# A three-block kernel on one core: group sums moved between projections, attention outputs copied out of their bank, the first low part moved

### Which function is being tuned?

```python
# state-space mixer: 32 heads in 4 groups
proj = xn @ in_w                                   # z, xbc, dt
y = y_diag + y_off + xs * d_skip                   # per head
yg = (y * silu(z)).reshape(b, s, G, SSD_D_INNER // G)
yg = rmsnorm(yg, 1.0).reshape(b, s, SSD_D_INNER) * norm_g
return yg @ out_w
...
# differential attention: 8 heads, two softmaxes each
o = (softmax(q1 @ k1) - lam * softmax(q2 @ k2)) @ v
o = rmsnorm(o, subln_g) * (1 - lambda_init)
return o @ out_w
```

### Which lines change?

It has three parts. In the scan, a group's sum is now one of the steps of the table: the first two sums stand between the two projections or output steps of their place, the third in front of its pair; the roots and the group norms follow the same order, the splits for the output steps come one head earlier, and GpSimd adds up the last tile of a group without first gating the next tile. In attention, ScalarE copies each head's output out of bank 3 before it squares it; the scaled output is made from the copy, TensorE's next product with the values waits for the square and no longer for the scaled output, and VectorE makes the scaled output after the second of the two attention items of a head. At the start, VectorE forms the low part of the first weight tile in front of the norm.

```diff
-GROUP_SUM_AT = {11: 0, 18: 1, 27: 2}
+GROUP_SUM_AT = {11: (0, 1), 17: (1, 1), 27: (2, 0)}
+
+def core_steps():
+    steps = {at: [(what, 2 * n), (what, 2 * n + 1)] for at, what, n in CORE_FILL}
+    for at, (g, behind) in GROUP_SUM_AT.items():
+        steps[at].insert(behind, ("sum", g))
+    return steps
+
+CORE_STEPS = core_steps()
...
 # TensorE, in the loop over the heads of the scan
-                    for at, what, n in CORE_FILL:
...
-                    if h in GROUP_SUM_AT:
-                        group_sum(GROUP_SUM_AT[h])
+                    for what, k in CORE_STEPS.get(h, ()):
+                        if what == "z":
+                            m = CONV_TILES + k
+                            project([UNIT_OF["w_ssd_in", m]], [ring(("in", m))[:, 0:S]])
+                        elif what == "out":
+                            if k == 0:
+                                accumulators("ssd")
+                            out_step(UNIT_OF["w_ssd_out", k], k, k % GU_SLOTS, k == 0)
+                        else:
+                            group_sum(k)
                     head_y(h)
...
 # ScalarE and VectorE, in the same loop
-                    for at, what, n in CORE_FILL:
-                        if at == h + 1 and what == "out":
-                            out_split(2 * n)
-                            out_split(2 * n + 1)
+                    for what, k in CORE_STEPS.get(h + 2, ()):
+                        if what == "out":
+                            out_split(k)
...
-                    if h - 1 in GROUP_SUM_AT:
-                        group_norm(GROUP_SUM_AT[h - 1])
...
+                    for what, k in CORE_STEPS.get(h, ()):
+                        if what == "z":
+                            ahead(UNIT_OF["w_ssd_in", CONV_TILES + k] + LEAD)
+                            z_tile(k)
+                        elif what == "out":
+                            ahead(UNIT_OF["w_ssd_out", k] + LEAD)
+                        else:
+                            group_norm(k)
...
 # GpSimd
             for k in range(XS_TILES):
                 gated(k)
-                if k:
+                if k % GT:
                     group_add(k - 1)
-            group_add(XS_TILES - 1)
+                if k % GT == GT - 1:
+                    group_add(k)
...
 # attention: TensorE, ScalarE, VectorE
                     if h:
-                        pe.wait_ge(sem("ao"), h)
+                        pe.wait_ge(sem("aosq"), h)
                     mm(bank[3][:, 0:S], v_sb[:, h * P:(h + 1) * P], a_p[h % 2][:, 0:S], True, False)
...
                     if h >= 2:
                         act.wait_ge(sem("aosum"), h - 1)
+                        act.wait_ge(sem("ao"), h - 1)
+                    act.activation(o_raw[h % 2], bank[3][:, 0:S], ACT.Copy).then_inc(sem("araw"), 1)
                     act.activation(o_sq[h % 2], bank[3][:, 0:S], ACT.Square).then_inc(sem("aosq"), 1)
...
-                    dve.scalar_tensor_tensor(o_out[h % 2], bank[3][:, 0:S], small[:, 3:4], o_rs[h % 2],
+                    dve.wait_ge(sem("araw"), h + 1)
+                    dve.scalar_tensor_tensor(o_out[h % 2], o_raw[h % 2], small[:, 3:4], o_rs[h % 2],
                                              ALU.mult, ALU.mult).then_inc(sem("ao"), 1)
...
                     scaled(h)
+                    attn_items(fills[1], fills[1] + 1)
                     if h >= 3:
                         out_split(h - 3)
                     if h >= 2:
                         out_full(h - 2)
-                    attn_items(fills[1], fills[1] + 1)
...
 # VectorE, first norm
                 dve.wait_ge(sem("params"), 16)
+                ahead(0)
                 norm(N_MIX0, lambda k: par("mix_g", k))
                 ahead(LEAD)
```

More of the change, by code:

```diff
@@ L339, in ring_order @@
             yield ("dec", h + AHEAD), ("exp", 2 * (h + AHEAD) + 1)
-        for at, what, n in CORE_FILL:
[L341 to L344, removed]
+        for what, n in CORE_STEPS.get(h, ()):
+            if what == "z":
+                yield ("in", CONV_TILES + n), ("z", n + 1)
+            if (what, n) == ("out", 0):
                 yield "free", "ssd"
                 yield "banks", (0, 1, 2, 3)
-        if h in GROUP_SUM_AT:
-            yield ("gsum", GROUP_SUM_AT[h]), ("gms", 2 * GROUP_SUM_AT[h] + 1)
+            if what == "sum":
+                yield ("gsum", n), ("gms", 2 * n + 1)
         if h % 2 == 0:
@@ L534, in build_program @@
         a_e, a_p, a_n = r.slots(2, 4 * S), r.slots(2, 3 * P), r.slots(2, 8)
-        o_sq, o_rs, o_out = r.slots(2, S), r.slots(2, S), r.slots(2, S)
+        o_sq, o_rs, o_out, o_raw = r.slots(2, S), r.slots(2, S), r.slots(2, S), r.slots(2, S)
         cos_sb, sin_sb, pos_f, ang, kk_f = (alibi[:, i * S:(i + 1) * S] for i in range(5))
```

### Where does the old version spend its time?

The page is one execution under the profiler, slowest core; times in us unless marked ns, Lnnn a source line. Parts: engine busy times, 40 slices in busy tenths (PEclk is TensorE's granted clock), DMA queues, the critical chain, the costliest instruction groups (busy, mean ns, idle before and its releaser), DMA issues.

```text
span 1138.2 us, 21392 instructions
## 1 busy us (share of the span) xinstructions
PE 1052.4 (92%) x8373; PEld 991.5 (87%) x8373; DVE 849.0 (75%) x1745; ACT 680.3 (60%) x1329; POOL 71.8 (6%) x92
## 2 busy tenths in 40 slices
PE   4999989699999999988899999998999998999996
PEld 3999867598999999877798999998988887898885
DVE  5998767668998897765658998887656666746664
ACT  5667664557555556665557655555647664647662
POOL 0000112212000001110103000000000001000001
PEclk9999989999999999998899999999999999999998
DMA  7454323236877764433235887765334324434300
GB/s 312 146 203 168 121 75 111 75 112 241 293 291 267 259 223 149 151 110 111 75 112 208 343 316 271 265 214 182 113 112 149 109 78 153 149 111 149 106 8 37
DMA packets 51091, 190.02 MB, mean 167 GB/s; under 512 B 3888, under 2 KB 28720, under 8 KB 30128
## 3 DMA queue, kind: packets, MB, share of 16 engines
q1 hardware_dynamic: 50992, 188.66, 46.4%
HBM read 187.59 MB, written 1.05 MB: 166 GB/s over the span
## 4 chain that ended last, share of the span: by engine, by line
PE 70%; issue 14%; DVE 10%; ACT 4%; POOL 2%; DMA 0%; POOLq 0%; ACTq 0%; DVEq 0%
PE bank L640 68%; DVE w_lo L1639 3%; PE bank L1042 1%; ACT w_hi L1148 1%; DVE arena L1896 1%; POOL arena L2292 1%; POOL arena L2283 1%; DVE arena L2251 1%; DVE h_lo L1671 1%; DVE sq L1645 1%; DVE h_lo L1653 1%; ACT arena L1414 0%; DVE xT L2255 0%; DMA xT<-x 0%; DVE arena L1872 0%
## 5 line engine op out<-in xcount | busy, mean ns | idle before, releaser
L640 PE MATMUL bank<-h_hi,w_hi 128*128 128x256 f32 x1544 | 445.2, 288 | 9.7 <-ACT h_hi L1166 8.3
L640 PE MATMUL bank<-h_hi,w_lo 128*128 128x256 f32 x1544 | 439.2, 284 | 9.5 <-DVE w_lo L1639 9.5
L640 PE MATMUL bank<-h_lo,w_hi 128*128 128x256 f32 x1544 | 439.9, 285 | 1.1 <-DVE h_lo L1671 0.9
L1639 DVE TENSOR_TENSOR w_lo<-raw_sb,w_hi 128x1024 fp32r<-128x1024 f32 (+1 forms) x297 | 360.0, 1222 | 91.5 <-ACT w_hi L1148 90.9
L1148 ACT ACTIVATE w_hi<-raw_sb 128x1024 fp32r<-128x1024 f32 (+1 forms) x297 | 309.6, 1051 | 74.5 <-PE bank L640 74.4
L640 PEld LDWEIGHTS bank<-h_hi,w_hi 128*128 128x128 f32 x1544 | 296.4, 192 | 25.0 <-issue 19.6
L640 PEld LDWEIGHTS bank<-h_hi,w_lo 128*128 128x128 f32 x1544 | 296.2, 192 | 10.2 <-DVE w_lo L1639 10.2
L640 PEld LDWEIGHTS bank<-h_lo,w_hi 128*128 128x128 f32 x1544 | 296.0, 192 | 2.0 <-DVE h_lo L1671 1.3
L640 PE MATMUL bank<-g_hi,w_hi 128*128 128x256 f32 x672 | 193.6, 288 | 16.6 <-DVE g_lo L1692 7.6
L640 PE MATMUL bank<-g_hi,w_lo 128*128 128x256 f32 x672 | 191.4, 285 | 0.0
L640 PE MATMUL bank<-g_lo,w_hi 128*128 128x256 f32 x672 | 191.4, 285 | 0.0
(11 more groups left out here) (193 smaller groups left out, 1171.9 us busy)
## 6 DMA issues: line engine op xcount, KB each, us to landing
raw_sb<-w_up SPq DMA_DIRECT2D x44, 1024.0 KB, 4.8
arena<-w_ada SPq DMA_DIRECT2D x24, 1024.0 KB, 6.5
raw_sb<-w_down SPq DMA_DIRECT2D x22, 1024.0 KB, 4.9
raw_sb<-w_ssd_in SPq DMA_DIRECT2D x20, 1024.0 KB, 4.8
raw_sb<-w_qz SPq DMA_DIRECT2D x20, 1024.0 KB, 4.8
raw_sb<-w_ssd_out SPq DMA_DIRECT2D x8, 1024.0 KB, 4.8
raw_sb<-w_attn_in SPq DMA_DIRECT2D x8, 1024.0 KB, 4.8
raw_sb<-w_out SPq DMA_DIRECT2D x32, 256.0 KB, 3.6
```

The source lines that it names most:

```text
L640: return pe.matmul(out, lhsT, rhs, start=start, stop=stop, skip_group_check=True)
L1639: dve.tensor_tensor(lo_of(v), raw_of(v), hi_of(v).bitcast(F32), ALU.subtract).then_inc(sem("wlo"), 1)
```

### How long did it take before?

| | |
|---|---|
| median of 3 runs | 1139.09 us (1137.38 to 1141.79) |
| the profiled execution, its own time | 1139.51 us |
| its span in the profile | 1138.2 us |
| TensorE matmul busy | 1052.4 us, 92% |
| VectorE busy | 849.0 us, 75% |
| ScalarE busy | 680.3 us, 60% |
| GpSimd busy | 71.8 us, 6% |
| granted TensorE clock, mean | 0.977 |

### What happened to the run time?

Faster: a run takes 1.4% less time than it did.

The kernel with the change takes 1123.38 us (median, 1121.62 to 1124.60) against 1138.41 us before (four runs, 1137.38 to 1141.79): a ratio of 0.9861, 95% interval 0.9839 to 0.9882. The profiled execution after took 1122.95 us, with a span of 1121.6 us against 1138.2.

A forecast was written before the change was run, and what follows sets the result against it. TensorE, busy for 92% of the span, was taken to bound the kernel, so only its waits and slow stretches could be won. Terms 2 + 3 + 1.6 + 4 + 3 + 7, about 20 us, gave 1119 us, range 1111 to 1131.

The forecast's parts named there:

- The start: First norm and projections: the low part formed before the norm lets the first projection run beside it; 2 us counted.
- The first output step: In the scan: its 5.3 us wait shrinks because the group sum comes one projection (2.8 us) earlier; about 3 us.
- The wait of 1.6 us at 210 us: In the scan: TensorE's wait there should go, since the split comes a head earlier; 1.6 us.
- The last wait: TensorE's 6.0 us at 224 us: about 4 should go, the last early group sum leaving before two output steps.
- The clock in the scan: Granted clock is 0.66 over ten microseconds after such a wait; shorter waits may keep 1.00; 3 us counted in all.
- Attention: Four waits for the scaled output, 9.8 us, end as the square frees the bank; 7 us back, rest becomes softmax waits.
- The way to a slower kernel: ScalarE's copies and earlier sums delay the softmax and splits by more than they free: about 1146 us; slower 0.02.

### Why was the prediction right, and which of its terms were not?

I forecast 1119 us, from 1111 to 1131 us; 1123.38 us was measured. The main cause is that TensorE, which is busy for over nine tenths of the span, waits less in two places. In the scan the new order of sums, splits and GpSimd's adds takes away 6.85 us of its idle time; in attention a bank that is freed earlier takes away 2.8 us of idle time and, since the clock then stays at 1.00, 5.0 us of busy time. Of the 16.6 us between the two traces 7.84 lie in the scan and 7.80 in attention. With the attention part alone the kernel took 1131.83 us, with the scan part alone 1129.60 us, against 1138.93 us for the kernel before beside them.

The sum was about 20 us; 15.0 us came by the medians, and the same terms measured in the traces add up to 15.7 us. That the two are so near is partly luck: one term was lost, one fell to a third, and the largest came out by another way than I had argued. Term by term:

- **The start, 2 us counted.** With the first low part formed in front of the norm, the first projection now runs beside the norm, and the next one waits for its own low parts, as argued: the last such wait ended at 22.55 us. The stretch is 1.45 us shorter, across the other traces 0.5 to 1.8 us. The mechanism was right, the size somewhat high.
- **The first output step, 3 us.** A sum one projection earlier was to let VectorE come sooner to the work that frees this step's bank. The wait fell from 5.31 to 2.48 us: VectorE began the group norm 7.6 us ahead of the step instead of 4.9 us (150.66 to 158.30 us, before 157.97 to 162.90). Right, though read from the traces; this sum wasn't moved by itself.
- **The wait of 1.6 us at 210 us, which "should go" with the earlier split.** This step failed. It became a wait of 2.45 us for a bank. The split, moved a head earlier, is 1.29 us of VectorE's work at 200.62 us, and VectorE reads the heads' bank behind it, until 203.48 us; the third sum, moved in front of the pair, starts at 203.53 us. With the third sum put back behind its pair of output steps the wait there was 0.64 us, but then the last wait was 4.25 us instead of 2.51, and the kernel took 1122.38 us, no different from the change. The early third sum moves a wait from the end to the front and gains nothing in the sum.
- **The last wait, 4 of 6.0 us.** It was to shrink because the last early sum leaves before two output steps. 2.51 of 5.97 us were left, 3.5 us gained: about the size that I counted. But only half of it, 4.25 - 2.51 = 1.7 us, came from that sum's new place, and the wait in front of the pair paid for that.
- **The clock in the scan, 3 us.** This was the other mis-sized term. I had hoped that shorter waits would keep the clock at 1.00; a wait of 2.5 us was still followed by half clock. The 0.66 that I had read was a mean over ten microseconds that began 2.9 us before the wait's end. Busy time fell by 1.0 us. Eight microseconds behind each of the three places, before:

```profile
162.90:170.90 8.00, 8.00 (x45) 8.00 (x46) 3.26 (x4) 6.14 (x7) 0.66 (x1) 0.64 0.01 2
210.03:218.03 8.00, 8.00 (x68) 7.41 (x69) 5.49 (x10) 2.92 (x5) 1.55 (x3) 1.00 0.17 40
224.47:232.47 8.00, 8.00 (x46) 8.00 (x47) 4.30 (x5) 2.65 (x5) 1.19 (x2) 0.64 0.01 2
```

  And after:

```profile
158.30:166.30 8.00, 8.00 (x52) 7.71 (x52) 3.93 (x6) 6.75 (x9) 0.65 (x1) 0.79 0.04 6
203.53:211.53 8.00, 8.00 (x54) 7.62 (x56) 5.99 (x12) 3.77 (x7) 0.73 (x1) 0.82 0.01 2
215.86:223.86 8.00, 8.00 (x53) 7.95 (x54) 4.30 (x5) 2.73 (x6) 1.17 (x2) 0.79 0.06 8
```

  The third number from the end is the granted clock. Before, TensorE ran at half clock behind two of the places, for about 5.7 and 5.5 us, and at full clock behind the other. After, it ran at half clock for a shorter time behind all three. As an estimate, what a stretch loses is its length times the part of the clock that is missing: 2.9 + 0 + 2.9 = 5.8 us before and 1.7 + 1.4 + 1.7 = 4.8 us after, which fits the 1.0 us of busy time. The waits are shorter, but more of them are followed by half clock.
- **Attention, 7 us.** That the freed bank ends the four waits was right, and the number came out, 7.80 us, but that it did was luck. I counted 9.8 us of waits, of which 2.8 would return as waits for the softmax, and nothing for the clock. In fact 7.0 us returned, so that idle time fell by only 2.8 us, and the clock, which I had left out here, gave 5.0 us of busy time. In the kernel before, the 8 us behind the first three of the four waits, and behind another wait of 2.48 us, ran at a clock of 0.79:

```profile
513.39:521.39 8.00, 8.00 (x52) 6.95 (x53) 4.23 (x14) 4.51 (x13) 0.00 (x0) 0.79 0.32 92
530.40:538.40 8.00, 8.00 (x49) 6.80 (x50) 3.70 (x13) 4.22 (x13) 0.00 (x0) 0.79 0.46 133
543.62:551.62 8.00, 8.00 (x47) 6.87 (x48) 4.11 (x14) 4.95 (x15) 0.73 (x1) 0.79 0.35 131
561.24:569.24 8.00, 7.69 (x45) 6.32 (x46) 5.37 (x18) 3.32 (x12) 0.73 (x1) 0.79 0.15 62
```

  Behind the fourth, of 1.25 us, the clock stayed at 1.00. After, no such stretch is left, although two waits of 2.4 us and more remain. The first new wait:

```profile
503.17 0.42 DVE L1989 TENSOR_TENSOR arena<-bank,rstd_sb 128x256 f32<-128x256 f32 x1
503.69 0.35 PE L651 MATMUL bank<-w_hi,h_hi 128*128 128x256 f32 x1 [1.77 <-issue]
```

  The trace names no releaser for it. VectorE had just finished reading a projection's bank (503.17 + 0.42 = 503.59 us), which fits a wait for that bank. The same step of VectorE ends 0.11 us ahead of the next new wait's end, at 535.16 us; ahead of the third, at 548.88 us, it is the last rotation of queries and keys. So TensorE now waits for other work of VectorE. This is read from the times and wasn't tried.

That the freed bank is the cause in attention is shown by runs that differ only in what TensorE waits for. With VectorE's order as before, the kernel took 1123.58 us with the bank freed and 1128.06 us with the wait for the scaled output, the stretch 142.78 against 150.72 us in the profiled runs. With VectorE's new order it took 1123.38 us freed and 1146.25 us with the wait. VectorE's order by itself gives nothing there (1123.58 against 1123.38 us). Nor does the copy by itself in the run that was profiled; two of its four runs were about 5 us faster, nearly as fast as with the bank freed, and why stays open, so the bank's worth is 7.9 us by the traces but only 4.5 us by the medians. The copy costs little: with the change ScalarE is busy for 1.1 us more in the stretch.

The way to a slower kernel that I had named, earlier sums that hold TensorE up, showed itself in one place, the 2.45 us ahead of the third sum, and was paid back at the end of the scan.

### What carries over to other kernels?

Where an engine waits for a bank, ask which reader frees it last: if that reader sits far back in another engine's order, a cheap copy by an engine with time to spare takes the bank out of that order. Price such a wait by the clock of the stretch behind it as well as by its own length, and don't count the clock back before the new waits of that stretch are known. When a step is moved earlier in an in-order program, look for the step that it pushes back; here one wait only changed places.

### What did the runs show of the hardware?

The length of a wait alone doesn't tell whether the clock falls behind it. Behind waits of 2.45 to 2.51 us in the scan the granted clock averaged 0.79 to 0.82 over 8 us. In attention one and the same wait of 2.48 us, for the same step of VectorE, was followed by 0.79 before (at 561.24 us, above) and by 1.00 after, as was another of 2.42 us:

```profile
535.16:543.16 8.00, 7.42 (x56) 7.07 (x56) 5.11 (x10) 7.07 (x16) 1.15 (x1) 1.00 0.14 59
545.06:553.06 8.00, 6.50 (x48) 5.76 (x49) 6.11 (x20) 3.72 (x14) 0.76 (x1) 1.00 0.28 115
```

And before, a wait of only 1.97 us (ended at 543.62 us, above) was followed by 0.79. What decides it, these runs don't show.

The averages are mixtures of two levels, half and full clock: behind the wait that ended at 158.30 us single matmuls of 128x256 take 0.28 us at first, then 0.42 us, and from 162.14 us 0.28 us again, and they start 0.12, 0.21 and 0.12 us apart. The Trainium skill, "TensorE: Matmul & The Clock Gate", Part 1, says that "the default state is throttled, and activity releases the throttle", and its table has two states, 1.2 and 2.4 GHz. The two spacings in this trace agree with two such levels; the durations, 0.42 and 0.28 us, differ by less than a factor of two.

At the start of the changed kernel, matmuls from 12.7 to 18.5 us take 0.40 to 0.58 us, as at half clock (0.28 us at full clock), while the table of stretches gives 1.00 for 10 to 20 us:

```profile
10.00:20.00 10.00, 7.24 (x28) 6.02 (x26) 7.12 (x17) 6.64 (x15) 0.00 (x0) 1.00 0.93 391
```

So the granted clock of the first microseconds can't be taken from that column here.
